# Expert weights of a mixture-of-experts block: down projections loaded through ScalarE's queue, gate-up through SyncE's

### What does this kernel compute?

```python
def expert_block(args):
    xb, e = args
    gu = xb @ w_gate_up[e] + b_gate_up[e]          # 1024 x 2048
    gate, up = gu[:, :D_EXPERT], gu[:, D_EXPERT:]
    gate = jnp.minimum(gate, SWIGLU_LIMIT)
    up = jnp.clip(up, -SWIGLU_LIMIT, SWIGLU_LIMIT)
    act = gate * jax.nn.sigmoid(SWIGLU_ALPHA * gate) * (up + 1.0)
    return act @ w_down[e] + b_down[e]             # 1024 x 1024
...
out = jnp.zeros((t + 1, d), h.dtype).at[row_tok].add(ys * row_w[:, None])[:t]
```

### Which lines change?

SyncE issues only the gate-up units (u below KT = 8). ScalarE issues the down units of the next expert, in its own queue, after it has copied the second half of the transposed activations of the current one. The last expert is peeled off ScalarE's loop, since it has no next one. The down weights of expert 0 are issued by SyncE as before.

```diff
             for q in range(1, GROUP):
-                for u in range(SLOTS - UNITS if q == 1 else 0, UNITS, 2):
+                for u in range(SLOTS - UNITS if q == 1 else 0, KT, 2):
                     refill(q, q, q, u)
             with sp.Fori(1, GROUPS) as g:
                 for q in range(GROUP):
-                    for u in range(0, UNITS, 2):
+                    for u in range(0, KT, 2):
                         refill(g * GROUP + q, g * GROUP + q, q, u)
...
+            def down_weights(n, e, q):
+
+                for u in range(KT, UNITS, 2):
+                    act.wait_ge(M["unit_used"], n * UNITS + (u + 2 - SLOTS))
+                    moe_weights(act, e, q, u)
+
...
-            def expert(p, g, q):
+            def expert(p, g, q, last=False):
...
                 act_columns(0, banks[7])
                 sigmoid(1)
                 act_columns(1, banks[4])
+                if not last:
+                    down_weights(n + 1, g * GROUP + q + 1, (q + 1) % GROUP)
...
-            with act.Fori(0, GROUPS) as g:
+            with act.Fori(0, GROUPS - 1) as g:
                 for q in range(GROUP):
                     expert(0, g, q)
+            for q in range(GROUP):
+                expert(0, GROUPS - 1, q, q == GROUP - 1)
```

More of the change, by code:

```diff
@@ L674, in _ @@
                 with act.If(fullest > p * CAP):
+                    down_weights(p * EXPERTS, 0, 0)
                     first_rows(p)
-                    with act.Fori(0, GROUPS) as g:
+                    with act.Fori(0, GROUPS - 1) as g:
                         for q in range(GROUP):
                             expert(p, g, q)
+                    for q in range(GROUP):
+                        expert(p, GROUPS - 1, q, q == GROUP - 1)
                     act.nop()
```

### What does the profiler show before the change?

One profiled execution on the slowest core, in us unless ns is written; L12 is line 12 of the kernel. 1 busy time (PEld: TensorE's weight loads), 2 busy tenths in 40 slices (PEclk: granted clock), 3 DMA queues, 4 the chain that ended last, 5 costly groups with the idle time before them and its releaser, 6 DMA issues.

```text
span 1263.6 us, 14782 instructions
## 1 busy us (share of the span) xinstructions
PE 1161.7 (92%) x5808; PEld 543.1 (43%) x5808; DVE 425.1 (34%) x810; ACT 214.0 (17%) x392; POOL 77.6 (6%) x86
## 2 busy tenths in 40 slices
PE   5589399999899999999999989999999989899998
PEld 4245287784443443334343433333333434343333
DVE  7567746334422222222322222222222222222222
ACT  3403424120210110111111101101110111011110
POOL 2763100000200000000000000000000000000000
PEclk9789599999999999999999999999999999999999
DMA  9963111286699999999999999999999999999994
GB/s 254 197 203 121 47 67 67 96 301 258 262 428 429 427 429 428 428 428 428 427 428 429 428 428 429 427 429 429 427 429 428 428 429 427 429 429 426 429 429 200
DMA packets 48049, 444.34 MB, mean 352 GB/s; under 512 B 7952, under 2 KB 9872, under 8 KB 23088
## 3 DMA queue, kind: packets, MB, share of 16 engines
q1 hardware_dynamic: 48016, 443.88, 86.0%
HBM read 442.68 MB, written 1.18 MB: 351 GB/s over the span
## 4 chain that ended last, share of the span: by engine, by line
PE 61%; DMA 30%; DVE 4%; SPq 3%; ACT 1%; issue 1%; DVEq 0%
PE bank L1392 25%; DMA ring<-w_gate_up 16%; DMA rest<-w_gate_up 12%; PE bank L1408 10%; PE bank L1246 5%; PE bank L1358 4%; PE bank L1365 4%; PE bank L1215 2%; PE bank L1291 2%; PE bank L1399 2%; DMA ring<-w_in 1%; PE bank L1285 1%; PE bank L1236 1%; DVE ring L808 1%; SPq L402 1%; PE bank L1262 1%
## 5 line engine op out<-in xcount | busy, mean ns | idle before, releaser
L1392 PE MATMUL bank<-ring,rest 128*64 128x512 f32 x1536 | 357.7, 605 | 16.4 <-DMA ring<-w_gate_up 15.9
L1392 PEld LDWEIGHTS bank<-ring,rest 128*64 128x64 f32 x1536 | 110.2, 139 | 239.5 <-issue 199.1
L498 ACT ACTIVATE rest<-bank 128x256 f32<-128x256 f32 (+3 forms) x198 | 94.6, 493 | 570.6 <-PE bank L1399 331.0
L1408 PE MATMUL bank<-ring,rest 128*64 128x512 f32 x768 | 175.4, 598 | 0.0
L1392 PE MATMUL bank<-rest 128*64 128x512 f32 x512 | 126.6, 605 | 16.6 <-DMA rest<-w_gate_up 16.6
L1027 DVE COPY rest<-bank 64x512 f32<-64x512 f32 x32 | 21.9, 683 | 318.2 <-PE bank L1408 318.2
L1002 DVE TENSOR_SCALAR rest<-bank 64x512 f32<-64x512 f32 x64 | 43.7, 683 | 176.2 <-PE bank L1392 176.2
L648 ACT ACTIVATE rest<-rest 64x512 f32<-64x512 f32 x64 | 40.0, 625 | 364.3 <-DVE rest L1002 364.3
L1358 PE MATMUL bank<-rest 128*128 128x128 f32 x544 | 95.7, 307 | 1.3 <-DVE rest L992 1.3
L1358 PEld LDWEIGHTS bank<-rest 128*128 128x128 f32 x544 | 74.2, 199 | 44.8 <-issue 40.5
L1408 PEld LDWEIGHTS bank<-ring,rest 128*64 128x64 f32 x768 | 50.8, 136 | 88.8 <-issue 85.0
(11 more groups left out here) (251 smaller groups left out, 807.3 us busy)
## 6 DMA issues: line engine op xcount, KB each, us to landing
ring<-w_gate_up SPq DMA_DIRECT2D x96, 2048.0 KB, 25.5
ring<-w_down SPq DMA_DIRECT2D x48, 2048.0 KB, 28.7
rest<-w_gate_up SPq DMA_DIRECT2D x32, 2048.0 KB, 25.5
rest<-w_down SPq DMA_DIRECT2D x16, 2048.0 KB, 28.7
ring<-w_in SPq DMA_DIRECT2D x19, 1024.0 KB, 7.9
ring<-w_out SPq DMA_DIRECT2D x4, 1024.0 KB, 6.5
rest<-b_tr SPq DMA_DIRECT2D x4, 512.0 KB, 17.2
ring<-coef_rows SPq DMA_DIRECT2D x8, 256.0 KB, 10.5
```

Of the source, the lines that this page charges most:

```text
L498: copy = lambda o, i, **k: nc.scalar.activation(o, i, ACT.Copy, **k)
L1392: ins = mm(banks[4 + ch][CAP * half:CAP * half + CAP, :], here[:, kt, CAP * b:CAP * b + CAP], slot(q, kt)[:, D * half + 512 * ch:D * half ...
L1408: ins = mm(banks[7][CAP * half:CAP * half + CAP, :], acT[:, kt, :], w[:, 512 * half:512 * half + 512], start=kt == 0, stop=kt == KT - 1)
```

### How long did it take before?

| | |
|---|---|
| median of 3 runs | 1263.3 us (1262.71 to 1267.34) |
| profiled execution | 1265.49 us, its span 1263.6 us |
| TensorE matmul busy | 1161.7 us, 92% |
| VectorE, ScalarE busy | 34%, 17% |
| chain that ended last | PE 61%, DMA 30%, DVE 4%, SyncE's issuing 3% |
| moved | 444.34 MB, 352 GB/s mean; nearly all in one hardware queue |

### Did it help?

The edit cost 0.82% of the run time.

| | before | after |
|---|---|---|
| median | 1265.26 us (1262.71 to 1267.34, 5 runs) | 1274.37 us (1271.69 to 1276.13, 5 runs) |
| ratio | | 1.0082, 95% interval 1.0062 to 1.0103 |
| profiled execution, its span | 1265.49, 1263.6 us | 1276.13, 1274.3 us |
| first refill issued (expert 1, units 4 and 5) | 341.16 us | 341.87 us |
| last weight byte moved, estimated | 1244.3 us | 1248.1 us |

What follows compares the result with a forecast made beforehand. The prediction took DMA transfers, full at 426 GB/s, to bound the experts. Everything would end 7 us later, the 2.6 us of idle start included; a little off for partial sharing gave 1269.5 us, 8 times in 10 within 1262 to 1276.

Steps and rivals of the forecast that it cites:

- A second queue adds no rate: Expert stage: the sixteen DMA engines are already full at 426 GB/s, so a second queue should add no rate.
- The queues share half and half: End of the experts: the down queue shares the engines half and half with gate-up, which therefore ends at 1248.8 - s.
- the discount for partial sharing: Whole kernel: a little taken off the forecast time in case the queues share only partially, giving 1269.5 us.
- 2.6 us of idle engines at the start, carried to the end: Refills of experts 1 and 2: engines idle some 2.6 us awaiting the late down pair, never won back.
- 4.4 us at the end, from the last gate-up pair of the last expert: Last expert: down bytes sharing the engines delay the gate-up pair that releases TensorE; 4.4 us besides the 2.6 at the start.
- ScalarE has room: ScalarE, 17% busy, has room for two issues an expert.
- The rival, order of arrival across queues (1264 us): Engines serve both queues by arrival, down stays behind its expert's gate-up, later work hides early idle time: 1264 us; no chance given.

### Why was the prediction right in direction and short in size?

The forecast was 1269.5 us over 1263.3, 6.2 us more. Measured were 9.1 us more (1274.37 over 1265.26, ratio 1.0082, 1.0062 to 1.0103), inside the range.

**Main cause.** The experts run at the pace of the transfers, and the second queue moves down bytes ahead of gate-up bytes that TensorE needs sooner. In the profiled execution about one and a half down transfers, 7.4 us, went ahead of the last gate-up pair of expert 28 (the experts are numbered 0 to 31). TensorE waited 6.14 us there, where no wait for weights in the experts was above 2.5 us before, and the kernel ended before the rest of its work had made that up: the end came 26.2 us after the last weight byte, against 19.3 us in the kernel before. It is shown from both sides. With one queue and the down pair asked for 10 to 15 us later, from expert 12 on, the kernel took 1.0002 of the time of before (0.9981 to 1.0023). With two queues and the pair asked for as early as before it took 1.0107 (1.0077 to 1.0137), with both down transfers ahead of the last gate-up pair and 30.3 us behind the last byte.

**A second queue adds no rate: right.** 428 GB/s before and after. The Trainium skill, page "DMA: Bandwidth & Descriptors", section "Rules for kernel authors", says that spreading transfers over issuing engines doesn't raise the bandwidth, because all use the same 16 engines. The trace agrees.

**The queues share half and half: right, and the discount for partial sharing was wrong.** In 10 us with both at work one queue took 50.8% of the engines and the other 49.3%. The forecast took 0.8 us off the 7 us that its sum gave (1263.3 and 7 are 1270.3, not 1269.5), for sharing that might be partial; the shares show no ground for it. The Trainium skill, page "DMA: Bandwidth & Descriptors", section "Queues, rings and completion order", has each DMA engine take turns between the queues that have work; these shares agree.

**2.6 us of idle engines at the start, carried to the end: the idle time right, its effect open.** In the first 10 us without the early down pair the engines moved what takes 7.6 us, so 2.4 us were idle. First refill to last byte grew by 3.1 us in one profiled execution and by 4.3 in another. With the down weights of the last four experts back in the first queue, the kernel was 0.38% slower than before (0.18 to 0.57), with 3.4 us more in that stretch and 1.4 us more behind the last byte; there the longer stretch does reach the end. With expert 1 taken back as well it was still 0.31% slower (0.09 to 0.54), with the idle time back one expert later. With only expert 1 taken back, the kernel took the same time as the changed one beside it (1274.29 and 1273.85 us), though the stretch was 1 to 2 us shorter; a difference of that size is within the intervals. How much of the start is in the 9.1 us stays open.

**4.4 us at the end, from the last gate-up pair of the last expert: the step that was mis-sized, at the wrong expert.** The sum let 4.6 us of down bytes pass that pair and put TensorE's last wait on it. In the profiled execution it was issued at 1220.5 and landed 23.0 us later, at 1243.5; TensorE wanted it near 1245.8. So there it was in time. The last wait was three experts earlier, and the measured term is 6.9 us (9.5 in the second profiled execution of the same kernel, where the last wait was in expert 30). The sum assumed 4.6 us of gate-up left when ScalarE issues the down pair. In expert 28 the down pair was issued at 1141.5 and the last gate-up pair landed 18.2 us later, with two gate-up transfers, 9.8 us, still to come, so more down bytes could pass. TensorE's lag isn't the same in each expert: after the change a wait of 6.1 us comes back about every 117 us, four experts, and between them TensorE, which needs 27.1 us an expert in the stretch without waits (108.5 us from the start of expert 0 at 334.0 to that of expert 4 at 442.6 before) where the transfers take 29.4, uses up the lead that the wait gave the transfers. The end depends on where the last such wait falls. Two smaller readings of the forecast were off without moving its sum. It put the landing of the last gate-up pair before the change at 1234.5 us, where the trace has 1236.1, which shifts the landing and the moment it is wanted alike. And the matmuls that it took for transposes, at 1223.90, gather rows; the transposes start at 1223.28 and end there.

**Left out of the sum: the clock after a long wait.** The stretches of the kernel after around the wait of expert 28 (from the left: the stretch, its length, the busy time of TensorE, then of the other engines; the third figure from the right is TensorE's granted clock, then come the share of the DMA engines and GB/s):

```profile
1149.00:1154.00 5.00, 4.03 (x18) 1.06 (x16) 0.88 (x5) 0.00 (x0) 0.00 (x0) 1.00 1.02 433
1154.00:1160.00 6.00, 0.23 (x2) 0.24 (x4) 0.00 (x0) 0.00 (x0) 0.00 (x0) 0.88 1.00 426
1160.00:1165.00 5.00, 5.00 (x14) 1.30 (x14) 0.00 (x0) 0.00 (x0) 0.00 (x0) 0.50 1.00 426
1165.00:1170.00 5.00, 5.00 (x25) 1.74 (x22) 3.06 (x5) 0.63 (x1) 0.00 (x0) 0.96 1.01 433
```

TensorE stood still from about 1153.6 to 1159.8, and then had a granted clock of 0.50, the level of 1.2 GHz, for 5 us: 32 matmul records took 9.86 us instead of 7.09. So 2.8 us of the 26.2 are slow matmuls. The Trainium skill's page "TensorE: Matmul & The Clock Gate", Part 1, describes half speed as the default that activity lifts; the stretch agrees. Shorter stops cost too. Before, around the wait of 2.44 us that ended at 1201.89:

```profile
1200.00:1205.00 5.00, 3.11 (x9) 0.93 (x10) 0.00 (x0) 0.00 (x0) 0.00 (x0) 0.73 1.00 426
```

The first twelve matmul records behind that wait took 4.33 us (1201.89 to 1206.22), and twelve at full clock take 2.58 (0.86 for every four from 1206.22 on). That is 1.75 us lost in the kernel before, so by this estimate the clock accounts for about 1.0 of the 6.9 us that the end grew by.

**ScalarE has room: right.** From 420 us on its waits behind the transposes are the same (298.5 us before, 298.6 after) and TensorE waits for it nowhere; its first two issues took 1.0 us.

**The rival, order of arrival across queues (1264 us), fell** with the half-and-half shares.

### What carries over to other kernels?

In this stage, whose transfers fill the DMA engines (428 GB/s with one queue and with two), a second queue changed the order of the bytes and not their rate: it let the new queue's bytes pass those already waiting. Before moving a stream to a queue of its own, ask which of the two is read first and how many bytes of the other can pass it; where the stage is slightly faster on TensorE than on the transfers, the price is paid once, at the last wait, and here an order kept for only the last four experts took about half of it away. A late request was harmless while other transfers were waiting (10 to 15 us later, 1.0002), and left the engines idle for about 2.4 us at the start of the stage, where none were.

### What did the runs show that was not expected?

- The same small surplus of the transfers over TensorE's work (29.4 against 27.1 us an expert) came out as waits of up to 2.5 us with one queue and as one of 6.1 us every four experts with two.
- One execution of the changed kernel ran the stage before the experts 6.2 us faster than another (first refill at 335.65 and 341.87 us) and ended 2.5 us earlier. The time behind the last byte (28.8 and 26.2 us) and the stretch before it (907.4 and 906.2 us) took back the rest. A single profile can't price a term of 2 us here.
